# A hybrid attention and retention layer on 8 cores: transposes by DMA replaced by transposes on TensorE and a second, transposed copy of the input

## The chip, the cores and the metric

The kernel runs on one Trainium2 chip, on 8 cores at once, each with its own part of the work and no exchange between them. The metric is device time in microseconds (us) of the slowest core, the median of three runs.

## The reference

One decoder layer on x (4 sequences, 8192 tokens, 1024 features, float32), cut to its core:

```
h = rmsnorm(x, norm_g)                       # r(token) = rsqrt(mean(x*x) + eps)
aq, ak, av, az, rq, rk, rv, rz = split(h @ w_in)   # 512,128,128,512,256,256,512,512 columns
a = sliding_window_attention(aq, ak, av, sinks) * silu(az)   # 8 heads, 2 kv heads, dim 64, window 128
r = groupnorm(retention(rotate(rq), rotate(rk), rv)) * silu(rz)
#   per chunk of 128: o = (q k^T * decay) v + (q * q_dec) state;  state = state*decay + k^T v
x = x + concat(a, r) @ w_out
return rmsnorm(x, final_g)
```

## The kernel before

Each core takes half a sequence: 32 chunks of 128 tokens (NM = 32). Since the retention state comes from the half ahead, each core first runs a **prefix** of 32 chunks (NP = 32) that only builds that state (a core with a first half runs it on zeros). Each engine has a program of its own; the order is written out by hand, and semaphores tie the engines together. All DMAs are issued by SyncE, in order; each later step of its queue stands behind the waits of the steps ahead.

**Prefix**, for tile i: ScalarE squares the rows (`square_x`, L612), GpSimd takes the power (`row_scale`, L1091), VectorE scales the rows to bf16 (`rows`, L788), TensorE transposes them (`transposes`, L365), VectorE or ScalarE evicts them to hT (`evict_rows`, L797 and L627), TensorE makes the retention keys (`prefix_keys`, L346 with 256 columns), VectorE rotates them pair by pair (L822 to L826, with a table that GpSimd makes at L1103), and `prefix_state` (L381) adds k^T h to four PSUM banks, five tiles behind the transposes. Meanwhile 16 pieces of the weights come in and are cast to bf16 by ScalarE (`cast_rest`) and VectorE (`centred_values`, L806 to L812). Seven slots hold x (NX), three hold weights (NST).

**Transition**: `project(0)`, the last states, the transposes of the accumulated state (L550) and its product with the value weights (L558).

**Main part**, iteration t on TensorE: `scores(t)` (L474), `project(t+1)` (queries and keys by feature L352, the rest by token L346), norms by ones (L438, L441), `retention_scores(t)` (L484), `state(t)` (L518), `gates(t+1)` (L346 with Wb), `values(t)` (L495), `retention_out(t)` (L508, L510), `output(t-2)` (L540). Three DMA transposes per iteration go through SyncE's queue: rows to hT (`rows_transposed`), rotated q and k to qkT (`qk_transposed`), mix to mixT (`mix_transposed`). VectorE ends an iteration with `residual(t-2)` and `retention_mix(t)` (L951); ScalarE has the exponentials, the squares and the evictions; GpSimd has the band mask (L1110) and the powers. A bank of the ring of four is used again only when VectorE or ScalarE has read it (`ring_bank`).

Of the kernel before, what the change touches and what calls it, by code (L numbers as in the profile page):

```python
# [16 lines left out]
D = 1024  # L17
# [10 lines left out]
A_RV, A_AK, A_AV, A_RQ, A_RK = 0, 512, 640, 768, 1024  # L28
B_AQ, B_AZ, B_RZ = 0, 512, 1024
# [8 lines left out]
NPE = 2  # L38
# [17 lines left out]
    + ["tp", "kp", "akav_p", "g", "gt", "gf", "aq", "nkp", "akav", "rqrk", "rvp", "nq", "scT", "az", "rz", "nk", "sc0", "sc1",
       "pv", "orr", "kv", "o0", "o1", "mt"]
# [16 lines left out]
def build_program(NP, NM):  # L74
# [7 lines left out]
    x_d = dram("x_all", [NT * CH, D], F32)  # L82
    cs_d = dram("cs_pre", [128, NP * 64], F32)
# [24 lines left out]
    g_col = sb("g_col_s", [128, 8], F32)  # L108
    vmean = sb("vmean", [128, 4], F32)
# [12 lines left out]
    sinks2 = sb("sinks2", [128, 8], F32)  # L122
# [5 lines left out]
    stat = slots("stat", 4, [128, 4], F32)  # L128
    hm = slots("hh", 2, [128, D], BF16)
# [12 lines left out]
    dkt = sb("dkt", [128, NP * 4], F32)  # L142
    PT = [[sb(f"PT{i}_{u}", [128, 1024], BF16) for u in range(2)] for i in range(2)]
# [11 lines left out]
    Sbf = slots("Sbfp", 2, [128, 2, 128], BF16)  # L155
# [8 lines left out]
    ring = hm + PT[0] + [mixT[0]] + mix + [mixT[1]]  # L164
# [4 lines left out]
    def hh(c):  # L169
        return ring[c % NHS] if c < NP else hm[(c - NP) % 2]  # L170
# [34 lines left out]
    def sp_program(e):  # L205
        w = Passed(e)

        def load_x(c):
            if c >= NX:
                if c - NX < NP:  # L210
                    w.wait_ge(s["hh_d"], c - NX + 1)
                else:
                    w.wait_ge(s["yy1"], c - NX - NP + 1)
            e.dma_start(out=xs[c % NX][:, 0:D], in_=x_d[c * CH:(c + 1) * CH, :]).then_inc(s[f"xl{c % NX}"], 16)

        def load_w(n):
# [5 lines left out]
            elif n < 18:  # L222
                kb, part = (n - 2) // 2, (n - 2) % 2
# [5 lines left out]
        def free_stage(n):  # L229
            if n < 2:  # L230
                w.wait_ge(s["wk"], 4 * (n + 1))
            elif n < 18:
                kb, part = (n - 2) // 2, (n - 2) % 2
                if part == 0:
                    w.wait_ge(s["wv"], kb + 1)
                    w.wait_ge(s["wa"], 2 * (kb + 1))
                else:
                    w.wait_ge(s["wb"], kb + 1)
            else:
                w.wait_ge(s["wo"], n - 18 + 1)  # L240
# [8 lines left out]

        e.dma_start(out=ident_bf[:, :], in_=idb_d[:, :]).then_inc(s["ident"], 16)  # L250
# [9 lines left out]
        load_w(2)  # L260
        nw = 3
        for c in range(5, NP + NPE):
            load_x(c)
            if c % 2 == 0 and nw < 18:
                load_w(nw)
                nw += 1
            if c == 12:
                e.dma_start(out=gate_all[:, 1024:2048], in_=cs_d[:, 1024:2048]).then_inc(s["cs1"], 16)
            if c == 28:
                for i, (t, d) in enumerate(((gn_col[:, 0:4], gn_d), (sinks, snk_d), (cdtab, cd_d), (masks, msk_d),  # L270
                                            (causal, cz_d), (fg_rep, fg_d))):
                    e.dma_start(out=t[:, :], in_=d[:, :]).then_inc(s[f"late{i}"], 16)
        while nw < 20:
            load_w(nw)
            nw += 1
        load_tb(NP)
        load_x(NP + 2)
        load_tb(NP + 1)
        load_x(NP + 3)
        load_tb(NP + 2)  # L280

        def rows_transposed(c):
            w.wait_ge(s["hh_a"], c - NP - NPE + 1)
            w.wait_ge(s["rz"], c - 2 - NP + 1)
            e.dma_start_transpose(out=hT[c % 2][:].rearrange("p (k t) -> p k t", k=8), in_=hh(c)[:]).then_inc(s[f"th{c % 2}"], 16)

        def qk_transposed(m):
            w.wait_ge(s["qkb"], NP // 2 + m + 1)
            if m >= 2:
                w.wait_ge(s["orr"], m - 1)  # L290
            e.dma_start_transpose(out=qkT[m % 2][:], in_=qkp[m % 2]).then_inc(s[f"tq{m % 2}"], 16)

        def mix_transposed(m):
            w.wait_ge(s["mixr"], m + 1)
            if m >= 2:
                w.wait_ge(s["o1"], m - 1)
            e.dma_start_transpose(out=mixT[m % 2][:].rearrange("p (k t) -> p k t", k=8), in_=mix[m % 2][:]).then_inc(
                s[f"tm{m % 2}"], 16)

        def store(m):  # L300
            w.wait_ge(s["fin"], m + 1)
            e.dma_start(out=out_d[m * CH:(m + 1) * CH, :], in_=yy[m % 2][:, 0:D]).then_inc(s[f"st{m % 2}"], 16)

        qk_transposed(0)
        rows_transposed(NP + 2)
        for n in range(20, 26):
            load_w(n)
        for t in range(NM):
            if t >= 1:
                mix_transposed(t - 1)  # L310
            if t + 4 < NM:
                load_x(NP + t + 4)
            if t + 3 < NM:
                load_tb(NP + t + 3)
            if t + 1 < NM:
                qk_transposed(t + 1)
            if t >= 3:
                store(t - 3)
            if t + 3 < NM:
# [14 lines left out]
    def pe_program(e):  # L334
        w = Passed(e)

        def rows_of(c):
            if c < NP + NPE:
                w.wait_ge(s["hTe_d"], n_hte(c, True))
                w.wait_ge(s["hTe_a"], n_hte(c, False))  # L340
            else:
                w.wait_ge(s[f"th{c % 2}"], 16 * ((c - NP - NPE) // 2 + 1))
# [13 lines left out]
        def transposes(c):  # L356
            w.wait_ge(s["hh_d"], c + 1)
# [10 lines left out]
        def prefix_keys(c):  # L368
# [6 lines left out]
            by_token(b[:, (c % 2) * 256:(c % 2 + 1) * 256], Wa, A_RK, 256, c).then_inc(s["kp"], 1)  # L375
# [14 lines left out]
        for i in range(NP + 1):  # L390
# [5 lines left out]
        w.wait_ge(s["wa"], 16)  # L396
# [3 lines left out]
        transposes(NP + 1)  # L400

        def project(j):
            c = NP + j
            b = ring_bank(j, 0)
            rows_of(c)
            if j == 0:
                w.wait_ge(s["wb"], 8)
            else:
                w.wait_ge(s["gaz"], j)
            for q in range(4):  # L410
                last = by_feature(b[:, q * 128:(q + 1) * 128], Wb, B_AQ + q * 128, c)
            last.then_inc(s["aq"], 1)
            if j == 0:
                w.wait_ge(s["sqk"], 1)
                w.wait_ge(s["rotw"], NP // 2)
                e.matmul(bank[7][:, 0:128], lhsT=ones_bf[:], rhs=sqk[:], start=True, stop=True).then_inc(s["nkp"], 1)
                rows_of(NP + 1)
# [861 lines left out]
```

## Time and profile before

| what | value |
|---|---|
| median of 3 runs | 657.73 us (656.84 to 657.81) |
| the profiled execution | 654.2 us |
| its span on the slowest core | 652.7 us (8 cores: 648.6 to 652.7) |
| TensorE busy | 586.6 us (90%) |
| VectorE, ScalarE, GpSimd busy | 480.5, 380.4, 195.4 us |
| DMA | 102.06 MB, mean 156 GB/s |

The span runs from the first to the last instruction. The busy times are shares of the whole; the kernel has a prefix, a main part and a tail with different limits, so they are to be read by stretch.

### The profile page before, as it was taken

How to read it: one execution, taken by the hardware profiler on the slowest of the kernel's cores; microseconds unless marked ns; L12 is line 12 of the kernel's file. 1: busy time of each engine (PE TensorE's matmuls, PEld its weight loads, DVE VectorE, ACT ScalarE, POOL GpSimd, SP SyncE). 2: the span in 40 equal slices, each digit the busy share in tenths (PEclk: the TensorE clock that was granted, in tenths of full speed). 3: DMA queues.
4: the chain of work that ended last, by engine and by line, in shares of the span. 5: the costliest groups of instructions: out<-in, count | busy, mean ns of one | idle time of the engine just before them, and what ended most of it. 6: DMA issues, size and time to landing. Idle time of an engine off the chain costs nothing.

```text
span 652.7 us, 15618 instructions; the slowest of 8 cores (648.6 to 652.7 us)
## 1 busy us (share of the span) xinstructions
PE 586.6 (90%) x4925; PEld 360.7 (55%) x4999; DVE 480.5 (74%) x990; ACT 380.4 (58%) x664; POOL 195.4 (30%) x253
## 2 busy tenths in 40 slices
PE   0588698797899999999999999999999999999974
PEld 0356466554555556655555666655555655556631
DVE  1679887656677777877777777787777778777774
ACT  2767656468666555665555666666665665654431
POOL 3645342003222222222222333333223222222230
PEclk9989888999899999999999999999999999999996
DMA  8999996455645775555565655466575546754212
GB/s 187 346 307 313 300 297 226 153 171 133 153 104 131 138 138 146 146 134 140 133 131 130 130 131 130 130 131 144 125 142 164 141 131 136 133 114 101 71 50 97
DMA packets 122193, 102.06 MB, mean 156 GB/s; under 512 B 101376, under 2 KB 101760, under 8 KB 122112
## 3 DMA queue, kind: packets, MB, share of 16 engines
q1 hardware_dynamic: 122112, 101.06, 60.7%
q8 instruction: 42, 0.69, 0.4%
q14 instruction: 39, 0.32, 0.2%
HBM read 59.88 MB, written 16.78 MB: 117 GB/s over the span
## 4 chain that ended last, share of the span: by engine, by line
PE 80%; DVE 8%; issue 5%; DMA 4%; ACT 2%; SPq 1%; DVEq 1%; POOL 0%; POOLq 0%; ACTq 0%
PE ps L346 37%; PE ps L540 17%; PE ps L352 10%; PE ps L474 4%; DMA xs<-x_all 3%; PE ps L495 2%; PE ps L381 2%; DVE rotu L822 1%; DVE hT L797 1%; PE ps L484 1%; PE ps L438 1%; DMA qkT<-qkp 1%; PE ps L510 1%; DVE rotw L823 1%; PE ps L518 1%
## 5 line engine op out<-in xcount | busy, mean ns | idle before, releaser
L346 PE MATMUL ps<-Wa,hT 128*128 128x512 bf16 (+2 forms) x1000 | 166.1, 315 | 23.4 <-DVE hT L797 21.7
L346 PEld LDWEIGHTS ps<-Wa,hT 128*128 128x128 bf16 x1032 | 88.6, 99 | 80.1 <-issue 23.6
L683 ACT ACTIVATE PT<-ps,negC 128x1024 bf16<-128x1024 f32 x64 | 70.9, 1108 | 87.2 <-PE ps L474 87.2
L1118 POOL TENSOR_TENSOR gns<-gns,neghalf 128x4 f32<-128x4 f32 x32 | 32.5, 1016 | 291.4 <-DVE gns L946 291.4
L346 PE MATMUL ps<-Wb,hT 128*128 128x512 bf16 x511 | 115.8, 379 | 0.4 <-ACT rv L672 0.4
L540 PE MATMUL ps<-Wo,mixT 128*128 128x512 bf16 x482 | 111.8, 385 | 2.7 <-DVE mixT L1060 1.2
L1110 POOL TENSOR_SCALAR_AFFINE_SELECT PT<-PT 128x1024 bf16<-128x1024 bf16 x63 | 80.8, 1302 | 29.1 <-ACT PT L683 28.7
L540 PEld LDWEIGHTS ps<-Wo,mixT 128*128 128x128 bf16 x512 | 49.3, 99 | 56.2 <-issue 4.8
L346 PEld LDWEIGHTS ps<-Wb,hT 128*128 128x128 bf16 x512 | 48.7, 98 | 53.7 <-issue 0.8
L612 ACT ACTIVATE junk<-xs 128x1025 bf16<-128x1025 f32 x64 | 68.6, 1072 | 15.0 <-DMA xs<-x_all 13.4
L1091 POOL TENSOR_TENSOR stat<-stat,neghalf 128x1 f32<-128x1 f32 x64 | 40.2, 628 | 119.9 <-ACT junk L612 116.5
L677 ACT ACTIVATE gate<-ps 128x512 f32<-128x512 f32 x64 | 38.1, 597 | 63.0 <-PE ps L346 63.0
L822 DVE TENSOR_TENSOR rotu<-ps,tb 128x512 f32<-128x512 f32 x48 | 33.2, 692 | 50.1 <-PE ps L346 48.9
L352 PEld LDWEIGHTS ps<-hT,Wb 128*128 128x128 bf16 x1024 | 61.0, 99 | 7.4 <-issue 0.6
L352 PE MATMUL ps<-hT,Wb 128*128 128x128 bf16 x1024 | 63.6, 221 | 0.0
L970 DVE SCALAR_TENSOR_TENSOR yy<-yy,stat,fg_rep_s 128x1024 f32<-128x1024 f32 (+1 forms) x33 | 41.0, 1245 | 7.6 <-POOL stat L1125 7.6
L847 DVE CAST kTa<-ps 64x128 bf16<-64x128 f32 x66 | 19.1, 289 | 35.8 <-PE ps L346 34.6
L859 DVE SCALAR_TENSOR_TENSOR gate<-gate,ps 128x512 f32<-128x512 f32 x64 | 43.4, 678 | 1.7 <-ACT gate L677 1.7
L960 DVE TENSOR_TENSOR yy<-ps,xs 128x512 f32<-128x512 f32 x64 | 41.0, 681 | 3.0 <-PE ps L540 3.0
L711 ACT ACTIVATE junk<-yy 128x1025 bf16<-128x1025 f32 x32 | 33.8, 1058 | 13.0 <-DVE yy L960 13.0
L474 PE MATMUL ps<-aqT,kTa 128*128 128x512 bf16 x127 | 33.7, 383 | 5.3 <-DVE mix L922 4.8
L672 ACT ACTIVATE rv<-ps 128x512 bf16<-128x512 f32 x32 | 19.1, 597 | 27.3 <-PE ps L346 27.3
(118 smaller groups left out, 913.2 us busy)
## 6 DMA issues: line engine op xcount, KB each, us to landing
xs<-x_all SPq DMA_DIRECT2D x64, 512.0 KB, 8.0
out<-yy SPq DMA_DIRECT2D x31, 512.0 KB, 2.9
wstage<-w_r SPq DMA_DIRECT2D x16, 640.0 KB, 9.2
tb<-tabs SPq DMA_DIRECT2D x32, 256.0 KB, 4.0
wstage<-w_o SPq DMA_DIRECT2D x8, 512.0 KB, 4.4
wstage<-w_k SPq DMA_DIRECT2D x2, 512.0 KB, 7.3
gate<-cs_pre SPq DMA_DIRECT2D x2, 512.0 KB, 11.8
fg_rep_s<-fg_rep SPq DMA_DIRECT2D x1, 512.0 KB, 9.7
```

What stands on the lines that cost most here:

```text
L346: last = e.matmul(out, lhsT=hT[c % 2][:, kb * 128:(kb + 1) * 128], rhs=W[:, kb, w0:w0 + n], start=(kb == 0), stop=(kb == 7))
L352: last = e.matmul(out, lhsT=W[:, kb, w0:w0 + 128], rhs=hT[c % 2][:, kb * 128:(kb + 1) * 128], start=(kb == 0), stop=(kb == 7))
L474: last = e.matmul(b, lhsT=kTa[slot][g][:], rhs=aqT[m % 2][:], start=not masked, stop=True)
L540: last = e.matmul(b, lhsT=mixT[m % 2][:, kb * 128:(kb + 1) * 128], rhs=Wo[:, kb, half * 512:(half + 1) * 512], start=(kb == 0), stop=(kb = ...
L612: e.activation(out=junk[:, 0:D + 1], in_=xs[sx][:, 0:D + 1], func=AF.Square, accum_out=stat[st][:, 0:1]).then_inc(s["sqx"], 1)
L683: e.activation(out=PT[m % 2][blk][:], in_=two(pairs(m)[blk]), func=AF.Exp, bias=negC[m % 2][:, 0:1], scale=ATT_SCALE).then_inc(s["exp0"] i ...
L822: e.tensor_tensor(out=u4, in0=src, in1=cC.unsqueeze(2).to_broadcast([128, 8, 2, 32]), op=ALU.mult).then_inc(s["rotu"], 1)
L859: e.scalar_tensor_tensor(out=o, in0=o, scalar=1.0, in1=ring_bank(j, 6 + gi), op0=ALU.add, op1=ALU.mult).then_inc(s["gaz"] if gi == 0 else ...
L960: e.tensor_tensor(out=yy[m % 2][:, half * 512:(half + 1) * 512], in0=ring_bank(m + 3, 8 + half), in1=xs[(NP + m) % NX][:, half * 512:(half ...
L970: e.scalar_tensor_tensor(out=y[:, a:z], in0=y[:, a:z], scalar=stat2[m % 2][:, 2:3], in1=fg_rep[:, a:z], op0=ALU.mult, op1=ALU.mult).then_i ...
L1091: e.tensor_tensor(out=st[:, 2:3], in0=st[:, 0:1], in1=neghalf[:, 0:1], op=ALU.pow).then_inc(s["rstd"], 1)
L1110: e.affine_select(out=p, in_=p, pattern=[[0, 8], [-sgn, 128]], compare_op=op, fill=0.0, base=0, channel_multiplier=sgn).then_inc(s["sel"], 1)
```

## The change

The normalization factor r is no longer applied to the rows ahead of the products. The host hands in a second input, x_t, which holds the main part's rows transposed (float32); GpSimd casts it to bf16 as hT (`transposed_rows`). r comes behind the products: as ScalarE's `scale` for values, rv and tanh; in the rotation's tables (`scaled_table` on GpSimd); by a tile Rb, r along the free axis, for queries and keys by feature. Rb is made by a DMA that writes r to DRAM (`store_r`) and one that reads it back for all partitions (`load_r`). In the prefix, rows are only cast (GpSimd from tile 3 on), and 1/sum of squares goes into the key table (`norm_squared`, `key_scale`).

Mix and the rotated q and k are transposed by TensorE (`mix_transposes`, `query_key_transposes`) and evicted by ScalarE (`evict_mix`, `evict_queries_keys`). The keys are kept once per half of the partitions with zeros in the other half (`kTp`), and so is the state (`Sbf`). Queries are evicted by VectorE. The decay of the state is multiplied by GpSimd (`decayed_state`). The weights come in another order, so that the transition can begin without the gates' weights, and four pieces (14 to 17) are loaded behind the prefix. The tail transposes the last mix in two halves, and the last two output tiles get slots of their own.

```diff
+        def load_r(c):
+            n = c - NP + 1
+            w.wait_ge(s[f"rs{n % 2}"], 16 * (n // 2 + 1))
...
+            e.dma_start(out=Rb[n % 3][:, :], in_=r_d[n:n + 1, :].partition_broadcast(128)).then_inc(s[f"rl{n % 3}"], 16)
...
-            e.dma_start_transpose(out=qkT[m % 2][:], in_=qkp[m % 2]).then_inc(s[f"tq{m % 2}"], 16)
...
-            e.dma_start_transpose(out=mixT[m % 2][:].rearrange("p (k t) -> p k t", k=8), in_=mix[m % 2][:]).then_inc(
...
+        def query_key_transposes(j):
+            p = ring_bank(9).bitcast(BF16)
+            w.wait_ge(s["qkb"], NP // 2 + j + 1)
+            w.wait_ge(s["Mk"], j + 2)
+            for i in range(4):
+                last = e.transpose(p[:, i * 128:(i + 1) * 128], qkp[j % 2][:, i * 128:(i + 1) * 128], ident_bf[:])
+            last.then_inc(s["qkt"], 1)
...
+        def rows(c):
+            w.wait_ge(s[f"xl{c % NX}"], 16 * (c // NX + 1))
+            if c >= NHS:
+                w.wait_ge(s["g"], c - NHS + 1)
+            e.tensor_copy(out=hh(c)[:], in_=xs[c % NX][:, 0:D]).then_inc(s["hh_p"], 1)
...
+        def norm_squared(p):
+            q = 2 * p % 8
+            if p >= 4:
+                w.wait_ge(s["dkr"], p - 3)
+            w.wait_ge(s["sqx"], 2 * p + 2)
+            e.reciprocal(out=rr[:, q:q + 2], in_=ssq[:, q:q + 2]).then_inc(s["rr"], 1)
...
             c = NP + j
-            b = ring_bank(j, 0)
+            b = ring_bank(0)
             rows_of(c)
-            if j == 0:
-                w.wait_ge(s["wb"], 8)
+            if j >= 1:
+                w.wait_ge(s["grz"], j)
```

Three places of the order. First, TensorE in one iteration of the main part, from `output` on (ps is PSUM, aqT the queries, kTa the attention keys). Before:

```order
L540 MATMUL ps<-Wo,mixT 128x512 x16
L474 MATMUL ps<-aqT,kTa_0 128x512
L474 MATMUL ps<-aqT,kTa_1 128x512
...
L352 MATMUL ps<-hT,Wb 128x128 x32
L352 MATMUL ps<-hT,Wa 128x128 x8
L346 MATMUL ps<-Wa,hT 128x128 x8
L346 MATMUL ps<-Wa,hT 128x512 x16
L438 MATMUL ps<-sqq,ones_bf 128x512
L441 MATMUL ps<-sqk,ones_bf 128x128
L484 MATMUL ps<-qkT 128x128 x4
L518 MATMUL ps<-rv,qkp 128x128 x4
L346 MATMUL ps<-Wb,hT 128x512 x16
```

The same place now:

```order
L549 MATMUL ps<-ident_bf_s,qkp 128x128 x4
L640 MATMUL ps<-Wo,mixT 128x512 x16
...
L415 MATMUL ps<-hT,Wa 128x128 x40
L409 MATMUL ps<-Wa,hT 128x128 x8
L409 MATMUL ps<-Wb,hT 128x512 x8
L409 MATMUL ps<-Wa,hT 128x512 x8
L496 MATMUL ps<-sqq,ones_bf 128x512
L499 MATMUL ps<-sqk,ones_bf 128x128
L586 MATMUL ps<-qT,kTp 128x128 x4
L618 MATMUL ps<-rv,qkp 128x256 x2
L528 MATMUL ps<-ident_bf_s,mix 128x128 x8
L409 MATMUL ps<-Wb,hT 128x512 x16
```

Twelve transposes of 128x128 came in (L549 and L528); the rest is the same work in the same order.

Second, TensorE in the transition, from the keys of the last prefix tile on. Before:

```order
L346 MATMUL ps<-Wa,hT 128x512 x16
L438 MATMUL ps<-sqq,ones_bf 128x512
L441 MATMUL ps<-sqk,ones_bf 128x128
L381 MATMUL ps<-mix,PT_1 128x512 x8
L381 MATMUL ps<-mixT,PT_1 128x512 x4
L346 MATMUL ps<-Wb,hT 128x512 x16
L550 MATMUL ps<-ident_bf_s,yy 128x128 x16
```

Now:

```order
L409 MATMUL ps<-Wa,hT 128x512 x8
L496 MATMUL ps<-sqq,ones_bf 128x512
L499 MATMUL ps<-sqk,ones_bf 128x128
L444 MATMUL ps<-mix,PT_1 128x512 x8
L444 MATMUL ps<-mixT,PT_1 128x512 x4
L651 MATMUL ps<-ident_bf_s,yy 128x128 x16
L659 MATMUL ps<-Wa,yy 128x256 x16
...
L409 MATMUL ps<-Wb,hT 128x512 x24
L549 MATMUL ps<-ident_bf_s,qkp 128x128 x4
```

All that needs Wb (24 matmuls) moved behind the first state and `scores(0)`.

Third, GpSimd in the prefix (tb is the key table, stat the norm, hh, mix, mixT and PT_0 slots of one ring of row tiles). Before:

```order
L1091 TENSOR_TENSOR stat<-stat,neghalf 128x1 x2
L1103 TENSOR_TENSOR tb<-gate,dkt 128x256 x2
L1091 TENSOR_TENSOR stat<-stat,neghalf 128x1 x2
L1103 TENSOR_TENSOR tb<-gate,dkt 128x256 x2
```

Now:

```order
L1298 CAST mixT<-xs 128x1024
L1298 CAST hh<-xs 128x1024
L1340 TENSOR_TENSOR tb<-gate,dkr 128x256 x2
L1298 CAST hh<-xs 128x1024
L1298 CAST mix<-xs 128x1024
L1340 TENSOR_TENSOR tb<-gate,dkr 128x256 x2
```

The powers left this stretch, and a cast of 1024 elements per tile took their place.

## Rows read from the trace of the kernel before

**Rows 1.** The page: span, and busy time of each engine.

```profile
span 652.7 us, 15618 instructions; the slowest of 8 cores (648.6 to 652.7 us)
PE 586.6 (90%) x4925; PEld 360.7 (55%) x4999; DVE 480.5 (74%) x990; ACT 380.4 (58%) x664; POOL 195.4 (30%) x253
```

**Rows 2.** Windows: stretch, length, busy PE, PEld, DVE, ACT, POOL, clock, DMA.

```profile
64.00:88.00 24.00, 18.66 (x142) 12.88 (x143) 19.91 (x35) 15.33 (x24) 11.60 (x18) 0.86 0.98 300
178.00:609.00 431.00, 428.10 (x3652) 257.27 (x3706) 335.31 (x724) 257.63 (x464) 126.38 (x136) 1.00 0.58 132
```

**Rows 3.** Waits of PE: for whom, us in total, times, longest.

```profile
PE ps L346 <- DVE hT L797: 21.7, 12, 4.2
PE ps L365 <- DVE hh L788: 18.7, 2, 16.9
PE ps L474 <- DVE mix L922: 4.8, 2, 2.5
```

**Rows 4.** Timeline of PE in the prefix: start, us, what, idle before.

```profile
22.80 1.86 PE L346 MATMUL ps<-Wa,hT 128*128 128x256 bf16 x8 [2.06 <-DVE hT L797]
35.80 1.06 PE L365 MATMUL ps<-ident_bf_s,mix 128*128 128x128 bf16 x8
...
112.62 0.61 PE L365 MATMUL ps<-ident_bf_s,mixT 128*128 128x128 bf16 x8
...
118.74 0.61 PE L352 MATMUL ps<-hT,Wa 128*128 128x128 bf16 x8
```

**Rows 5.** DMA view, 0 to 16 us and 16 to 112 us.

```profile
DMA packets 1199, 2.93 MB, mean 183 GB/s; under 512 B 382, under 2 KB 509, under 8 KB 1199
...
DMA packets 8028, 29.30 MB, mean 305 GB/s; under 512 B 1154, under 2 KB 1411, under 8 KB 8017
```

**Rows 6.** Timeline of PE behind the transition, with scores(1) and scores(2).

```profile
136.10 1.95 PE L352 MATMUL ps<-hT,Wb 128*128 128x128 bf16 x32
...
154.76 1.29 PE L474 MATMUL ps<-aqT,kTa 128*128 128x512 bf16 x4 [2.53 <-DVE mix L922]
...
170.18 1.50 PE L474 MATMUL ps<-aqT,kTa 128*128 128x512 bf16 x3 [2.29 <-DVE mix L922]
```

**Rows 7.** Chain that ended last: the 16 transposes of the state, and an output's start.

```profile
135.37 0.89 PE ps L550 x16
...
604.11 0.05 issue
```

**Rows 8.** Timeline of PE in the tail, from scores(31).

```profile
622.95 1.03 PE L474 MATMUL ps<-aqT,kTa 128*128 128x512 bf16 x4
...
637.82 0.75 PE L593 MATMUL ps<-ident_bf_s,mix 128*128 128x128 bf16 x8 [3.46 <-DVE mix L951]
639.72 6.19 PE L540 MATMUL ps<-Wo,mixT 128*128 128x512 bf16 x16 [1.15 <-DVE mixT L1060]
```

**Rows 9.** GpSimd's instructions by line: ns min, median, max.

```profile
L1110 POOL TENSOR_SCALAR_AFFINE_SELECT PT<-PT x63: 1091/1097/1547, 147.9 to 626.4; 128x1024 bf16<-128x1024 bf16 x63
...
L1103 POOL TENSOR_TENSOR tb<-gate,dkt x32: 607/612/1091, 18.4 to 102.0; 128x256 f32<-128x256 f32 x32
```

**Rows 10.** Groups by line: busy, mean ns, idle before and releaser.

```profile
L822 DVE TENSOR_TENSOR rotu<-ps,tb 128x512 f32<-128x512 f32 x48 | 33.2, 692 | 50.1 <-PE ps L346 48.9 <-POOL tb L1103 1.0 <-issue 0.2
L621 ACT ACTIVATE hh<-xs,stat 128x1024 bf16<-128x1024 f32 x30 | 34.2, 1139 | 1.3 <-POOL stat L1091 1.3
L661 ACT ACTIVATE aqT<-ps 128x512 bf16<-128x512 f32 x32 | 18.9, 590 | 2.8 <-PE ps L352 2.6
L704 ACT ACTIVATE Sbfp<-Sst 128x256 bf16<-128x256 f32 x32 | 13.1, 408 | 0.0
L627 ACT ACTIVATE hT<-ps 128x1024 bf16<-128x1024 bf16 x11 | 11.2, 1020 | 20.6 <-PE ps L365 20.6
L825 DVE TENSOR_TENSOR PT<-rotu,rotw 128x256 bf16<-128x256 f32 x16 | 7.4, 466 | 1.7
L788 DVE TENSOR_SCALAR mix<-xs,stat 128x1024 bf16<-128x1024 f32 x8 | 5.9, 747 | 0.0
```

More of the change, by code:

```diff
@@ L82, in build_program @@
     x_d = dram("x_all", [NT * CH, D], F32)
+    xT_d = dram("x_t", [NM * CH, D], F32)
+    r_d = dram("r_row", [NM + 1, CH], F32, kind="Internal")
     cs_d = dram("cs_pre", [128, NP * 64], F32)
@@ L253, in sp_program @@
         load_w(1)
-        load_x(0)
         load_x(1)
-        e.dma_start(out=gate_all[:, 0:1024], in_=cs_d[:, 0:1024]).then_inc(s["cs0"], 16)
         e.dma_start(out=dkt[:, :], in_=dk_d[:, :]).then_inc(s["dkt"], 16)
-        for c in range(2, 5):
+        load_cs(0)
+        for c in range(2, NP + 2):
             load_x(c)
[L260 to L272, printed above, removed]
@@ L277, in sp_program @@
+        store_r(NP - 1)
+        load_r(NP - 1)
+        store_r(NP)
+        load_r(NP)
+        load_w(14)
+        load_tb(NP)
+        load_w(15)
+        load_xT(NP + 1)
+        load_w(16)
+        store_r(NP + 1)
+        load_w(17)
+        for i, (t, d) in ((2, (cdtab, cd_d)), (3, (masks, msk_d)), (4, (causal, cz_d))):
+            e.dma_start(out=t[:, :], in_=d[:, :]).then_inc(s[f"late{i}"], 16)
+        load_r(NP + 1)
         load_x(NP + 2)
         load_tb(NP + 1)
+        load_xT(NP + 2)
@@ L304, in sp_program @@
[L304 to L307, printed above, removed]
+            e.dma_start(out=out_d[m * CH:(m + 1) * CH, :], in_=rows_out(m)[:, 0:D]).then_inc(s[f"st{m % 2}"], 16)
         for t in range(NM):
-            if t >= 1:
-                mix_transposed(t - 1)
             if t + 4 < NM:
@@ L388, in key_value @@
             by_token(b[:, 128:256], Wa, A_AV, 128, c).then_inc(done, 1)
-        for i in range(NP + 1):
+        for i in range(NP):
             if i >= 5:
@@ new lines, in last_transposes @@
+        def last_transposes(part, b):
+            if part == 0:
+                w.wait_ge(s["mixa"], NM)
+                w.wait_ge(s["exp0"], NM)
+            else:
+                w.wait_ge(s["mixr"], NM)
+                w.wait_ge(s["gg"], NM)
+            pb = b.bitcast(BF16)
+            for kb in range(4 * part, 4 * part + 4):
+                last = e.transpose(pb[:, kb * 128:(kb + 1) * 128], mix[(NM - 1) % 2][:, kb * 128:(kb + 1) * 128], ident_bf[:])
+            last.then_inc(s["mt"], 1)
@@ L776, in act_program @@
                 e.activation(out=fg_rep[:], in_=fg_rep[:], func=AF.Copy, scale=math.sqrt(D)).then_inc(s["fgs"], 1)
-        for m in range(NM - 3, NM):
-            square_y(m)
+        w.wait_ge(s["mt"], NM)
+        w.wait_ge(s["o1"], NM - 2)
+        e.activation(out=mixT[(NM - 1) % 2][:, 0:512], in_=bank[pairs(NM - 1)[0] + 1].bitcast(BF16)[:, 0:512],
+                     func=AF.Copy).then_inc(s["mixTe"], 1)
+        square_y(NM - 3)
+        square_y(NM - 2)
+        square_y(NM - 1)
     def dve_program(e):
@@ L1046, in dve_program @@
         t = NM - 1
+        causal_scores(t)
         finish(t - 3)
-        causal_scores(t)
-        residual(t - 2)
         denominator(t)
@@ L1245, in _core_inputs @@
     d["x_all"] = np.ascontiguousarray(np.concatenate([pre, main], 0), dtype=np.float32)
+    d["x_t"] = np.ascontiguousarray(main.reshape(NM, CH, 8, 128).transpose(0, 3, 2, 1)).reshape(NM * CH, D)
     d["cs_pre"], d["dk_pre"] = _prefix_tables(pos0[:NP])
```

750 lines of the change are left out of this document (464 added, 286 removed).

## The prediction

> **What bounds the kernel now.** I read the page first: TensorE is busy 90% of the span, the others have room [rows 1]. The windows say where the missing tenth lies: from 178 to 609 us TensorE is busy 428.1 of 431 us, VectorE 335 (12.1 us per iteration), ScalarE 258 (9.3), GpSimd 126 (4.6) [rows 2]. So the main part is bound by TensorE's instruction stream and nothing else. From scores(2) at 170.18 us to scores(31) at 622.95 us there are 29 iterations, 15.61 us each [rows 6, 8].
>
> The prefix is another matter. TensorE's waits are nearly all there: 21.7 us in 12 waits for VectorE's evictions, 18.7 us for the first scaled rows [rows 3]. From 64 to 88 us VectorE is busy 19.9 of 24 us, the DMA engines 98% of the time, and TensorE runs at a mean granted clock of 0.86, since it falls back to the lower level after some of these waits [rows 2]. The DMA view gives the supply: 2.9 MB until 16 us, then 305 GB/s until 112 us [rows 5]. The transposes of tile 5 start at 35.80 us, those of tile 31 at 112.62: 2.95 us per tile; the last prefix keys end at 118.74 [rows 4]. DMA and VectorE bound this part together. In the tail TensorE waits 3.5 us for the last mix, and the 16 products behind it take 6.2 us, at the low clock [rows 8].
>
> **What the change adds to the main part.** TensorE gets 12 transposes of 128 columns per iteration. The 16 of the same kind in the transition took 0.89 us [rows 7], 0.0556 each, so 0.67 per iteration and 19.3 us over the 29 iterations. The other matmuls move the same columns in fewer or equal instructions. The two new groups have a wait of their own; such a seam shows as 0.05 us of issue [rows 7], and may be hidden by matmuls in flight: 0 to 2.9 us over 58 seams, of which I take the middle, 1.5. That TensorE's stretch hides no more is plain, as it idles 2.9 us in 431 [rows 2].
>
> The others must fit into 16.3 us. VectorE takes over the eviction of the queries (0.69, as L822) and about 0.2 for state and keys: 13.0 us. ScalarE loses the rows (1.14) and the queries (0.59), gets the eviction of mixT (1.02), three small evictions of q and k and one more state copy (0.41 each), and 0.3 for a second square: 10.5 us [rows 10]. GpSimd gets a cast of 1024 elements, a table scaling of 512 and a product of 256 (0.61). The trace has no cast there. From below: the band mask, 1024 bf16 elements with one input, takes 1.10 us; from above: 256 elements with two inputs take 0.61, hence 2.4 for 1024 [rows 9]. One input and 1024 elements is the nearer likeness: 1.1 us, and GpSimd comes to about 7.
>
> By the Trainium skill, GPSIMD Engine Reference, section 3.1, a tight loop there needs about 1.8 cycles per element, which would make the cast an estimated 1.5 us, and the page's rule is to keep elementwise work on VectorE; section 4.1 calls one-input operations roughly line-rate, which the 1.10 us row bears out.
>
> I then laid one iteration by rows, T being the start of scores. The queries' products of the next iteration now wait for the second gate on VectorE (`grz`), before it was the first. VectorE reaches that gate at T+15.4, and it is wanted at T+17.1. mixa is there at T+14.1 for T+16.3; the transposed q and k are evicted by T+14.3 for T+18.9; Rb is asked for more than an iteration ahead. All slacks are over 1.5 us, so no wait is added and TensorE stays the bound.
>
> **Front.** The aim is the start of scores(2), at 170.18 before [rows 6].
> - Start. x(0) now is the first load and its rows wait for no norm, so the first keys start when their weights are cast, near 14 us, not 22.8 [rows 4]. That matters only if the stream can follow.
> - Stream. 32 tiles of x (16.8 MB), the keys' weights (1.05), ten pieces (6.55), tables (1.1) and one tile of x_t (0.5) stand in the queue until x(31): 26.0 MB. 16 + (26.0 - 2.9)/0.305 = 91.7 us [rows 5], 2.6 us per tile against 2.95.
> - VectorE loses 0.75 us of scaling per tile [rows 10]; TensorE needs about 2.2 per tile at full clock. GpSimd needs 1.1 + 0.6 per tile. All can follow 2.6.
> - `norm_squared` holds VectorE's queue until x three tiles ahead is squared, so three tiles of about 2.2 us are left at 91.7 + 1.3. The last keys end at about 100.5, 18 us earlier than 118.7.
> - Transition. The r round trips (two DMAs in sequence, some 2 us each, behind the loads in the queue) end near 103 and are wanted from 102 to 105. rv(0) ends near 107. Only then can piece 14 be cast and piece 17 be asked for; it is cast at about 115. States, transposes, first state and scores(0) fill TensorE until 114.7. Gates(0) and the q/k transposes then end at 120.5.
> - Two short iterations follow, without output: 24 us of work and 4 to 5 of waits for mixa, as before (2.53 and 2.29 [rows 6]). scores(2) starts near 149.5.
>
> Such a hand-laid front leaves out small stalls; I add 2.5 us: 152.0, a gain of 18.2. Its bounds are 149 (nothing missed) and 162 (2.95 us per tile stays).
>
> **Tail.** From scores(31) to the end it is 29.7 us. Now the first half of mix is transposed once the attention part stands, `causal_scores` goes ahead of `finish`, and only four transposes and eight products are left behind the last `retention_mix`. Laid by the same rows the last residual ends at 18.6 and not 23.8: a gain of 5 (bounds 3 and 6).
>
> **Sum.** 652.7 - 18.2 + 19.3 + 1.5 - 5.0 = 650.3, that is 2.4 us less. The profiled execution took 654.2, 3.5 under the median of 657.7; I subtract the 2.4 from the median: 655.3 us.
>
> **Rivals.**
> - *The front goes as laid, or better* (scores(2) at 149, seams hidden): 5 us less, 650. For it: the stages have 10 to 20% of room each. Against: cold stretches of TensorE's clock.
> - *GpSimd paces the prefix, and the kernel is slower.* Place: the casts of tiles 3 to 31. GpSimd instructions stretch by 0.45 to 0.48 us when VectorE is in their way (1.10 to 1.55, 0.61 to 1.09 [rows 9]). Two sums of 0.47 per pair and a share of `centred_values` give some 0.6 us per tile: 1.1 + 0.6 + 0.6 = 2.3, under 2.6. With a cast of 1.5 it would be 2.7, with 2.0 it would be 3.2 and the last keys would end near 114: only 4 to 5 us of the front gain are left, and 657.7 - 4.5 + 20.8 - 5 = 669. It decides from a cast of about 1.5 us on. The Trainium skill, SBUF — State Buffer, section Who interferes with whom, says that a VectorE operation with two SBUF inputs and a GpSimd operation that reads SBUF exclude each other; the stretched maxima agree.
> - *The transition stalls*: SyncE stands at the r round trips while loads of the gates' weights wait behind it, and TensorE waits 4 us more for Wb: 659. For it: piece 17 is asked for last and its time is only just enough.
> - *The main part gets a wait*: the `grz` wait is missed by 0.4 us each iteration, some 12 us: 667. Against: 1.7 us of slack.
> - *The transposes fill gaps*: main part stays at 15.61, 635. The idle of 2.9 us in 431 all but excludes it [rows 2].
>
> **Chances.** As forecast (652 to 658.5) 0.40, front as laid 0.20, GpSimd 0.18, transition 0.11, new main wait 0.09, no cost 0.02. Within 0.2% (1.3 us, about what a measurement of this kernel can tell) lies some of the forecast and of the transition's case: 0.15. Faster: 0.50; slower: 0.35. The range reaches from the good front, 648, to the milder GpSimd and wait cases, 667; the forecast's own is 652 to 658.5.
>
> **What would show it.** Main iterations of 16.3 us with TensorE at 99%; new L528 and L549 groups of about 0.056 us per transpose; the last prefix keys near 100 us; casts of 1.1 us on GpSimd; scores(2) near 152 us; some 25 us from scores(31) to the end. The forecast is wrong if the tiles still come every 2.95 us, if a wait for Wb or Rb of several us stands in the transition, or if an iteration is over 16.5 us.

## The result, and the profile after

The changed kernel takes **971.1 us** (median of 4 runs, 959.6 to 980.6) where the kernel before takes 657.3 (655.6 to 657.8, measured beside it): a ratio of **1.472, 95% interval 1.458 to 1.486**. The forecast was 655.3 us, at most 667. One thing for the numbers further down: in many runs of the kernels made for this study some cores were granted 0.81 of TensorE's clock for some 165 us and ended 26 us behind the others, so where a few us matter, cores that kept the full clock (mean 0.97 or more) are compared; such cores of the kernel before took 646 to 658 us.

The page of the changed kernel: span, busy time of each engine, DMA packets, and the chain that ended last.

```profile
span 971.9 us, 16779 instructions; the slowest of 8 cores (942.3 to 971.9 us)
PE 675.5 (70%) x5158; PEld 404.2 (42%) x5233; DVE 509.9 (52%) x1024; ACT 435.7 (45%) x784; POOL 303.8 (31%) x351
...
DMA packets 38390, 96.69 MB, mean 99 GB/s; under 512 B 8992, under 2 KB 13600, under 8 KB 38304
...
DMA 65%; issue 18%; SPq 10%; PE 4%; DVE 2%; POOL 0%; ACT 0%; DVEq 0%; POOLq 0%; ACTq 0%
DMA r_row<-rst 56%; DMA xs<-x_all 7%; SPq L294 3%; DMA tb<-tabs 2%; SPq L260 2%; PE ps L640 2%; SPq L305 1%; PE ps L409 1%; SPq L319 1%; SPq L311 1%; PE ps L444 0%; SPq L74 0%; SPq L368 0%; SPq L270 0%; SPq L273 0%
```

TensorE fell from 90% of the span [rows 1] to 70%, and no other engine took its place. The chain names one DMA for 56% of the span: `r_row<-rst`, the write of a tile's 128 factors r, 512 bytes in all. Its waits on SyncE (us in total, times, longest):

```profile
SPq L74 <- DMA r_row<-rst: 511.8, 26, 24.8
SPq L74 <- DVE yy L1162: 43.1, 4, 16.9
```

26 waits of 19.7 us on average (12.7 to 19.3 on the other cores), on the queue through which every load and store of the kernel is issued. The chain in the middle of the main part (start, us, what) shows one of them:

```profile
501.14 0.78 SPq L294
...
502.01 21.46 DMA r_row<-rst
...
523.59 0.32 SPq L319
```

The timeline of SyncE over the same stretch (start, us, what):

```profile
502.01 0.85 SPq L311 DMA_DIRECT2D r_row<-rst  x1
523.59 0.32 SPq L319 DMA_DIRECT2D Rb<-r_row  x1
526.89 0.98 SPq L311 DMA_DIRECT2D r_row<-rst  x1
550.60 0.32 SPq L319 DMA_DIRECT2D Rb<-r_row  x1
```

The write is issued at 502.01 and the broadcasting read behind it at 523.59, 21.6 us later; the next pair takes 23.7. Between a read and the next write lie 3.3 us, in which SyncE issues all other loads of an iteration. So an iteration is 25 us long and not 16.3, and SyncE's queue is what sets it.

TensorE's waits have many names and little of the cause (us in total, times, longest):

```profile
PE ps L608 <- DVE scD L1082: 77.5, 20, 15.0
PE ps L496 <- ACT sqq L762: 35.6, 19, 7.1
PE ps L415 <- issue: 23.7, 9, 6.3
```

These stand where [rows 3] had the prefix's evictions. They name the VectorE or ScalarE instruction in between, which itself waits for Rb or for tables: VectorE idles 93.2 us in 26 waits for Rb. Windows of the stretches of [rows 2] and of the main part (columns as there):

```profile
64.00:88.00 24.00, 21.71 (x195) 15.73 (x198) 22.77 (x43) 17.57 (x26) 17.78 (x21) 1.00 0.98 323
...
112.00:170.00 58.00, 15.12 (x82) 8.27 (x85) 6.26 (x16) 13.32 (x19) 2.61 (x2) 0.59 0.50 78
400.00:500.00 100.00, 74.27 (x545) 42.66 (x554) 53.82 (x108) 44.38 (x84) 30.94 (x32) 0.86 0.60 77
```

In the prefix TensorE does more than before (21.7 of 24 us against 18.7 [rows 2]) and at the full clock. Then the first write of r starts at 95.5 us, and from 112 to 170 TensorE is busy 15 of 58 us. The loss begins with the first use of r and never before. What the DMA engines do meanwhile is seen best from 113 to 131 us, when SyncE stands behind the second write (DMA view: packets, and the queue's share of the 16 engines):

```profile
DMA packets 289, 0.08 MB, mean 5 GB/s; under 512 B 160, under 2 KB 288, under 8 KB 288
...
q1 hardware_dynamic: 288, 0.07, 8.9%
```

Almost nothing moves, and still the 512 bytes take 18.9 us (issued at 112.09, the read at 131.02). In the main part the 400 to 500 window is different: the engines count as 60% busy and move 77 GB/s. The kernel before had 58% with 132 GB/s [rows 2], but it also has the DMA transposes; the run without the write, further down, is the like case, and there 34% go with 116 GB/s.

### The profile page after: what moved, and what is told of

Read it like the earlier page. It is cut to its first block, busy times and chain, and to the rows that moved or that the text cites. A ratio compares the mean times of both kernels' runs of the same rounds, so it can differ in the third digit from the quotient of the medians.

```text
span 971.9 us, 16779 instructions; the slowest of 8 cores (942.3 to 971.9 us)
## 1 busy us (share of the span) xinstructions
PE 675.5 (70%) x5158; PEld 404.2 (42%) x5233; DVE 509.9 (52%) x1024; ACT 435.7 (45%) x784; POOL 303.8 (31%) x351
## 4 chain that ended last, share of the span: by engine, by line
DMA 65%; issue 18%; SPq 10%; PE 4%; DVE 2%; POOL 0%; ACT 0%; DVEq 0%; POOLq 0%; ACTq 0%
DMA r_row<-rst 56%; DMA xs<-x_all 7%; SPq L294 3%; DMA tb<-tabs 2%; SPq L260 2%; PE ps L640 2%; SPq L305 1%; PE ps L409 1%; SPq L319 1%; SPq L311 1%; PE ps L444 0%; SPq L74 0%; SPq L368 0%; SPq L270 0%; SPq L273 0%
## 5 line engine op out<-in xcount | busy, mean ns | idle before, releaser
L409 PE MATMUL ps<-Wb,hT 128*128 128x512 bf16 (+1 forms) x993 | 220.4, 373 | 38.3 <-ACT rv L782 17.9
L409 PEld LDWEIGHTS ps<-Wb,hT 128*128 128x128 bf16 x1024 | 100.6, 103 | 131.9 <-issue 61.0
L1162 DVE SCALAR_TENSOR_TENSOR yy<-yy,stat,fg_rep_s 128x1024 f32<-128x1024 f32 x30 | 38.5, 1283 | 140.3 <-POOL stat L1362 140.3
L415 PE MATMUL ps<-hT,Wa 128*128 128x128 bf16 x1288 | 86.7, 230 | 25.2 <-issue 23.7
L415 PEld LDWEIGHTS ps<-hT,Wa 128*128 128x128 bf16 x1288 | 82.0, 103 | 35.7 <-issue 31.6
L409 PE MATMUL ps<-Wa,hT 128*128 128x128 bf16 (+1 forms) x519 | 84.3, 308 | 13.4 <-ACT sqq L762 13.4
L805 ACT ACTIVATE gate<-ps,rst 128x512 f32<-128x512 f32 x64 | 43.8, 686 | 75.1 <-PE ps L409 74.0
L1317 POOL TENSOR_SCALAR tb<-tb,rst 128x512 f32<-128x512 f32 x32 | 50.8, 1587 | 75.1 <-DMA tb<-tabs 75.0
L1026 DVE TENSOR_TENSOR aqT<-ps,Rb 128x512 bf16<-128x512 f32 x32 | 22.1, 691 | 86.9 <-DMA Rb<-r_row 77.5
L409 PEld LDWEIGHTS ps<-Wa,hT 128*128 128x128 bf16 x520 | 43.1, 102 | 45.3 <-issue 16.9
## 6 DMA issues: line engine op xcount, KB each, us to landing
tb<-tabs SPq DMA_DIRECT2D x32, 256.0 KB, 11.3
```

Source lines behind the costliest of these rows:

```text
L409: last = e.matmul(out, lhsT=hT[c % 2][:, kb * 128:(kb + 1) * 128], rhs=W[:, kb, w0:w0 + n], start=(kb == 0), stop=(kb == 7))
L415: last = e.matmul(out, lhsT=W[:, kb, w0:w0 + 128], rhs=hT[c % 2][:, kb * 128:(kb + 1) * 128], start=(kb == 0), stop=(kb == 7))
L805: e.activation(out=gate[j % 2][:, gi * 512:(gi + 1) * 512], in_=ring_bank(7 + gi), func=AF.Tanh, scale=r_col(NP + j)).then_inc(s["tanh"], 1)
L1162: e.scalar_tensor_tensor(out=y[:, a:z], in0=y[:, a:z], scalar=stat2[m % 2][:, 2:3], in1=fg_rep[:, a:z], op0=ALU.mult, op1=ALU.mult).then_i ...
L1317: e.tensor_scalar(out=tb[tbx(c)], in0=tb[tbx(c)], scalar1=r_col(c), scalar2=None, op0=ALU.mult).then_inc(s["tbr"], 1)
```

## The experiments

Two questions: does the write stop SyncE alone, or also the DMA engines; and what about it is slow. A third came up later: what the change is worth without it.

**The write taken out.** Left out: q and k are scaled by a constant row and not by r.

```
 def store_r(c):
     w.wait_ge(s["rstd"], n + 1)
-    e.dma_start(out=r_d[n:n + 1, :].rearrange("o t -> t o"), in_=r_col(c))...
 def load_r(c):
-    w.wait_ge(s[f"rs{n % 2}"], 16 * (n // 2 + 1))
-    e.dma_start(out=Rb[n % 3][:, :], in_=r_d[n:n + 1, :].partition_broadcast(128))...
+    e.dma_start(out=Rb[n % 3][:, :], in_=cd_d[n:n + 1, 0:CH].partition_broadcast(128))...
```

> The changed kernel without the DMA that writes r to DRAM; Rb is read by the same broadcasting DMA from a row of a constant input (positive, of r's order), at the same place of the queue. Left out: the true factor r on queries and keys by feature. Theory A (the write's completion, 16 to 24 us after its issue, holds SyncE's queue, and nothing else in the change costs much): the time falls to what was forecast for the whole change, 648 to 662 us, with iterations of 16.3 us. Theory B (the read with its 128 descriptors, or the third input stream, is what costs): stays above 800 us.

Median 686.5 us, 663.4 in the run in which all cores kept the clock (653 to 662 us per core). The broadcasting read is still there 33 times. So the write, and the wait for it, are worth 308 of the 314 us lost. On core 3 of the profiled run (656.0 us), timeline of TensorE:

```profile
157.16 0.59 PE L574 MATMUL ps<-aqT,kTa 128*128 128x512 bf16 x2 [2.25 <-DVE mix L1111]
...
587.78 0.38 PE L494 MATMUL ps<-sqq,ones_bf 128*128 128x512 bf16 x1
604.00 0.38 PE L494 MATMUL ps<-sqq,ones_bf 128*128 128x512 bf16 x1
...
629.43 1.03 PE L574 MATMUL ps<-aqT,kTa 128*128 128x512 bf16 x4
```

scores(2) starts at 157.2, an iteration takes 16.22 us (604.00 - 587.78; 16.29 as the mean of the 29), scores(31) starts at 629.4 and the end is 26.6 us behind it. Apart from the wait for a short write, this run is the kernel that the prediction had in mind, and the section below measures its steps here. Its window over the stretch of [rows 2]:

```profile
178.00:609.00 431.00, 431.00 (x3772) 263.30 (x3770) 364.73 (x719) 299.23 (x557) 210.98 (x216) 1.00 0.34 116
```

**The read one iteration later.** Complete computation; in SyncE's loop `load_r` takes the row whose write was issued an iteration earlier.

```
-            if t + 3 < NM:
-                load_r(NP + t + 3)
+            if t + 2 < NM:
+                load_r(NP + t + 2)
```

> The changed kernel with each read of r put one iteration later in SyncE's queue, behind the next tile's write; nothing is left out. Theory A1 (only the wait in the queue costs; the write itself harms nobody): each write has over 16 us to complete, iterations fall to 17 to 19 us and the kernel to 690 to 740 us. Theory A2 (the writes also occupy the DMA engines, so that the loads behind them come late): iterations stay above 21 us, kernel above 800 us.

967.2 us (one run), as slow as the changed kernel. Waits of SyncE, and the DMA view from 300 to 400 us with the loads of x in it (the last figure is the median from issue to landing):

```profile
SPq L74 <- POOL rst L1301: 260.8, 31, 21.3
...
SPq L74 <- DMA r_row<-rst: 54.2, 4, 17.3
```

```profile
DMA packets 3439, 7.60 MB, mean 76 GB/s; under 512 B 896, under 2 KB 1411, under 8 KB 3430
...
xs<-x_all SPq DMA_DIRECT2D x3, 512.0 KB, 10.5
```

SyncE waits for the write for 54 us now, not 512, and nothing is gained. It still stands, 261 us for the next r, but that r comes from a tile of x whose load lands after 10.5 us (4.0 in the kernel before). So the wait for the write in SyncE's queue is not the whole loss (A1 fell), and the late loads speak for A2, that the write keeps the DMA engines themselves. The next run shows it without any such wait.

**The kernel before with such a write added.** One write of 128 x 4 bytes per iteration, 29 in all, for which nothing waits until the kernel ends.

```
             if t + 3 < NM:
                 load_tb(NP + t + 3)
+                w.wait_ge(s["ebias"], 1)
+                e.dma_start(out=r_d[t:t + 1, :].rearrange("o t -> t o"), in_=neghalf[:, 0:1]).then_inc(s["rsx"], 16)
```

> The kernel before, with one added DMA per iteration for the first 29: 128 values of 4 bytes from 128 partitions to one row of 512 bytes in DRAM, for which nobody waits until the end. Theory A1 (the write only delays whoever waits for it): 655 to 665 us. Theory A2 (it occupies the DMA engines that loads, stores and DMA transposes need): 750 us and more, with loads landing after 10 us in place of 4.

887.5 us (2 runs, 882.3 and 892.8), 230 more, 7.9 per write. The cores differ (777 to 881 us in the profiled run), and what follows is from its slowest core. DMA issues from 300 to 400 us (count, KB each, median us to landing), first of the kernel before, then with the write:

```profile
xs<-x_all SPq DMA_DIRECT2D x7, 512.0 KB, 4.0
...
mixT<-mix SPq DMA_TRANSPOSE x7, 3.0
```

```profile
xs<-x_all SPq DMA_DIRECT2D x4, 512.0 KB, 16.0
...
hT<-hh SPq DMA_TRANSPOSE x4, 23.7
mixT<-mix SPq DMA_TRANSPOSE x4, 18.0
```

A load of 512 KB lands after 16.0 us and not 4.0 (5.0 to 11.5 on the other cores), and the transposes of mix after 18.0 and not 3.0. Nothing else of the change is in this kernel, no read of the row either, and nothing waits for the write: what is queued on the same DMA engines is held up by it (A2).

**The values farther apart.** As many pieces, as small, with the same waits on SyncE, but 512 bytes apart in DRAM, then 64, 16 and 8. Left out: Rb is read from a constant row, as in the first run.

```
-    r_d = dram("r_row", [NM + 1, CH], F32, kind="Internal")
+    r_d = dram("r_row", [NM + 1, CH * 128], F32, kind="Internal")      # 128, 16, 4, 2 floats apart
-            e.dma_start(out=r_d[n:n + 1, :].rearrange("o t -> t o"), in_=r_col(c))...
+            e.dma_start(out=r_d[n:n + 1, :].rearrange("o (t x) -> t (o x)", x=128)[:, 0:1], in_=r_col(c), ...)...
```

> The changed kernel with the 128 values of r written 512 bytes apart in DRAM, each on a line of its own; SyncE waits for them as before, but the read takes a constant input's row (left out: the true factor on queries and keys). Theory C1 (writes into one and the same 512 bytes are put one behind another, about 0.12 us each): with separate lines the write completes in 3 to 5 us and the kernel takes 650 to 680 us. Theory C2 (128 descriptors of 4 bytes are slow wherever they go): it stays above 900 us.

> As the run with r's values 512 bytes apart (Rb read from a constant row, so the true factor is left out of q and k), but the values 64 bytes apart: 8 of them share 512 bytes. If the pieces stand in each other's way only within 64 bytes, a write takes 2 to 3 us as there and the time is 685 to 690 us, or about 660 at the full clock. If it is a stretch of 512 bytes within which they queue, 8 pieces share one, 16 stretches: the write takes a time between the 2.7 us and the 21 us, nearer to 2.7 if each stretch has its own queue (8 x 0.12 = 1 us), and the run is below 720.

> As the runs with the values of r spread (Rb from a constant row, so the true factor is left out of q and k), with the values 16 bytes apart: 4 of them share 64 bytes, 32 share 512. With 512 and 64 bytes between them a write landed in 2.2 and 2.4 us (median), with 4 bytes in 16 to 24. If they queue within 64 bytes, 4 of them take about a quarter of the 16's time, 4 to 6 us, and the run stays below 720 us. If they queue within 512 bytes, 32 pieces at 0.117 us would be 3.8 us over the 2.3, and the run comes out alike; if the writes near one another anywhere in a row queue, it is 16 us again and over 900.

> As the runs with the values of r spread (Rb from a constant row, so the true factor is left out of q and k), with the values 8 bytes apart: 8 of them share 64 bytes, 64 share 512. 16 bytes apart, 4 to a 64-byte line, a write landed in 2.9 us (median); 4 bytes apart, 16 to a line, it took 16 to 24. If what costs is the number of pieces in a line, in proportion, 8 of them take 8 to 12 us and the run is slower than 700 us by some tens. If it costs only when pieces touch one another (4-byte neighbours), the write lands in about 3 us and the run stays at about 687.

| apart | values in 64 bytes | SyncE's wait for a write, mean of each core | write to landing, median of each core | time |
|---|---|---|---|---|
| 512 B | 1 | 1.6 to 2.7 us | 1.7 to 2.9 us | 687.1 (cores at full clock 654 to 661) |
| 64 B | 1 | 1.8 to 2.8 | 1.5 to 2.9 | 686.3 (655 to 662) |
| 16 B | 4 | 2.2 to 3.0 | 2.4 to 3.4 | 687.4 (655 to 666) |
| 8 B | 8 | 3.7 to 7.8 | 4.9 and 6.3 (given for two cores) | 714.1 (one run) |
| 4 B (the changed kernel) | 16 | 12.7 to 19.7 | 16 to 22 (from issue to the read behind it) | 971.1 |

The means are worked out from the waits of SyncE; two of those rows, 16 bytes apart on core 3 (2.3 us a wait) and 8 bytes apart on the slowest core (6.5):

```profile
SPq L74 <- DMA r_row<-rst: 59.5, 26, 7.8
```

```profile
SPq L74 <- DMA r_row<-rst: 168.8, 26, 11.7
```

Small descriptors as such cost little: 128 of them, 512 bytes apart, land in 1.7 to 2.9 us (C2 fell). What costs is that they land close together (C1). At 64 bytes apart eight values share 512 bytes, and nothing is lost; the loss comes between 16 and 8 bytes, and roughly triples from 8 to 4. It is not in proportion to the values in 64 bytes: four were expected to take 4 to 6 us and took 2.4 to 3.4, eight were expected to take 8 to 12 and took 4.9 and 6.3 where a landing is given. That writes into a common short stretch take turns would fit all five rows, but how long that stretch is they do not say: with the spacing the whole row of 128 values shrinks too, from 64 KB to 512 bytes, and no run keeps one and changes the other. Whether the DMA engines or the memory make them take turns was not tried either. That the first four rows have Rb from a constant row is no rival: the run before them has no read at all, and a run below reads back a row that was just written.

**r spread by TensorE.** Complete computation, no DMA of r at all: GpSimd scales the identity by r, TensorE multiplies ones by it, VectorE evicts the row.

```
+    e.tensor_scalar(out=dg[n % 3][:], in0=ident_bf[:], scalar1=r_col(c), scalar2=None, op0=ALU.mult)...      # GpSimd
+    e.matmul(out, lhsT=ones_bf[:], rhs=dg[n % 3][:], start=True, stop=True)...                               # TensorE
+    e.tensor_copy(out=Rb[n % 3][:], in_=b)...                                                                # VectorE
```

> The changed kernel, complete, with the round trip of r taken out of the DMA queues: GpSimd multiplies the identity by r (a 128x128 diagonal in bf16), TensorE multiplies ones by it (one matmul of 128 columns a tile), VectorE copies the product into Rb. If the writes of r are the whole loss, cores that run at the full clock come near the 656 to 662 us of the run without the writes, with some 0.055 us of TensorE, 0.2 to 0.4 of VectorE and 0.6 to 1.1 of GpSimd more in an iteration, neither of which bounds it: 655 to 665 us. If something else in the change had been hidden under the stalls (the tables scaled by GpSimd, the masks that come late), it stays over 675.

664.3 us in the run in which all cores kept the clock, 688.5 median; cores at the full clock 655 to 663. The forecast 655 to 665 holds, and an iteration grew by what one matmul of 128 columns costs, from 16.22 to 16.27. This is the change as it was meant, and it is about 1% slower than before: 664.3, in the one run of 4 in which all cores kept the clock, against 656.3.

**One row of 512 bytes.** Complete computation. The row made by TensorE is written from one partition and read back by the changed kernel's broadcasting read; the round trip stays, in the main part one iteration later in SyncE's queue, and the 4-byte pieces go.

```
-            e.dma_start(out=r_d[n:n + 1, :].rearrange("o t -> t o"), in_=r_col(c))...
+            e.dma_start(out=r_d[n:n + 1, :], in_=Rt[n % 3][0:1, :])...
```

> The round trip of r through DRAM kept, with the same broadcasting read behind it, but what is written is one row of 512 bytes out of one partition (made by TensorE as in the run with r by TensorE) instead of 128 pieces of 4 bytes. If the 4-byte pieces into one 512-byte row are the cause, each write takes 2 to 3 us and the run comes to 657 to 680 us. If any write and read back through DRAM in SyncE's queue costs a stall of some 20 us, it stays over 900.

674.0 us with all cores at the full clock (666 to 673 per core). Waits of SyncE on core 1, for the row to be made and for its write:

```profile
SPq L74 <- DVE Rt L1046: 213.3, 32, 21.9
...
SPq L74 <- DMA r_row<-Rt: 6.7, 5, 2.1
```

A row written in one piece holds SyncE 1.3 us a wait, at most 2.1 (3.2 on another core). The 10 us over the run before it lie ahead of scores(2), which starts at 166.2 and not 156.4. Up to there SyncE stands 45.5 us for the row to be made (`Rt`) and 5.8 us for its write, so the 10 us come with the way the row is made and ordered here; they were not taken apart further. The spread write is the better measure of the round trip's place: 512 bytes apart and waited for as in the changed kernel, with r straight from its column, scores(2) starts at 158.5 (core 2), 1.3 us behind the run without the write:

```profile
158.45 0.59 PE L576 MATMUL ps<-aqT,kTa 128*128 128x512 bf16 x2 [2.25 <-DVE mix L1113]
```

**The mix by DMA again.** The run with r by TensorE, with the mix of all tiles but the last two transposed by DMA.

```
+        def mix_transposed(m):
+            w.wait_ge(s["mixr"], m + 1)
+            e.dma_start_transpose(out=mixT[m % 2][:].rearrange("p (k t) -> p k t", k=8), in_=mix[m % 2][:])...
-            if t >= 1:
-                mix_transposes(t - 1, ring_bank(6))
```

> The run with r by TensorE, and the mix transposed by DMA again for all tiles but the last two, so 8 of the 12 added transposes of an iteration leave TensorE. In the run without the writes an iteration was TensorE-bound at 16.22 us, and one transpose took 0.0556 us: 8 x 0.0556 x 28 = 12.5 us less, 643 to 650 us at the full clock, below the 657 of before. Rival: the transposing DMA is late for the output matmuls (it took 3.0 us alone) or lets TensorE idle at the seams, then 655 to 665.

660.1 us at best, cores at the full clock 653 to 664, ratio 1.010 to the kernel before with interval 1.005 to 1.014: a miss, 8 fewer transposes saved 0.12 us an iteration (16.15), not 0.445. Timeline of TensorE (start, us, what, idle before), first with the transposes, then without:

```profile
246.91 0.38 PE L619 MATMUL ps<-rv,qkp 128*128 128x256 bf16 x2
247.13 0.61 PE L528 MATMUL ps<-ident_bf_s,mix 128*128 128x128 bf16 x8
247.57 3.62 PE L399 MATMUL ps<-Wb,hT 128*128 128x512 bf16 x16
```

```profile
247.60 0.38 PE L628 MATMUL ps<-rv,qkp 128*128 128x256 bf16 x2
248.14 3.61 PE L408 MATMUL ps<-Wb,hT 128*128 128x512 bf16 x16 [0.16 <-ACT rv L793]
```

The gates' products come 0.66 us behind the start of the state's with transposes between them, and 0.54 without. They reuse the bank of rv, which ScalarE has just begun to evict. The transposes had stood in front of a wait.

**That bank made free.** The first gate product goes to the bank that the mix transposes left empty.

```
-            w.wait_ge(s["rv"], j + 1)
-            by_token(ring_bank(7), Wb, B_AZ, 512, c)...
+            w.wait_ge(s["rotw"], NP // 2 + j + 1)
+            by_token(ring_bank(6), Wb, B_AZ, 512, c)...
```

> The run with the mix by DMA saved only 0.12 us an iteration instead of 0.445: the transposes had stood where TensorE otherwise waits for ScalarE to evict rv, whose bank the next gate product reuses (0.16 us of idle time before it in each of 31 iterations). Here that product goes into the bank that the mix transposes have left empty. If the bank was the wait, an iteration falls from 16.15 to about 15.83 us, and 29 x 0.32 = 9.3 us less than that run give 645 to 651 us, below before's 656. Rival: the idle time moves to the next reader (the attention outputs, or the output product that now waits for the gate), then an iteration stays above 16.05 and the time at 655 to 660.

Timeline of TensorE on core 6, the same product in two iterations:

```profile
231.23 0.38 PE L503 MATMUL ps<-sqq,ones_bf 128*128 128x512 bf16 x1
...
247.06 0.38 PE L503 MATMUL ps<-sqq,ones_bf 128*128 128x512 bf16 x1
```

An iteration is 15.83 us, to the hundredth what was expected, and cores at the full clock took 645 to 655 us, some 2 less than cores of the kernel before (medians 649.7 and 652.1). But the whole chip took 679.8 us (median of 8, 677.0 at least), ratio 1.035 with interval 1.032 to 1.037: in none of the 8 runs did all cores keep the clock. As a kernel for the chip none of the versions beats the one before.

## Why the prediction was wrong

**The step that failed** is in the transition: "The r round trips (two DMAs in sequence, some 2 us each, behind the loads in the queue) end near 103", and for the main part "Rb is asked for more than an iteration ahead". The 2 us for the write came from no row. As it stands in the diff the write is 128 pieces of 4 bytes that land side by side; it takes 16 to 22 us from issue to the read behind it and holds up the other loads, and 33 of them are issued. That is worth 308 us, and it turned a TensorE-bound iteration of 16.3 us into one of 25 us that SyncE's queue and the DMA engines set. The same bytes 512 apart take about 2 us, in one piece 1.3 us a wait. I had priced a DMA by its bytes and its fixed time, and had not looked at how the pieces lie at the target. The read was undersized too, but that cost little: it lands after 3.8 us in the run with one row and after 6.2 in the changed kernel, not 2.

The nearest rival, "SyncE stands at the r round trips", had the right place and a price of 4 us, once. It took the stall for a matter of order in the queue. The second and the third run show that it is more: with the wait moved or with none at all the loads are late.
The other steps, measured in the run without the write (core 3) and, where it is named, in the changed kernel:

- *Main part, transposes and seams*: forecast 15.61 + 0.67 + 0.05, so 16.3 us an iteration. Measured 16.22 (mean of the 29: 16.29), with TensorE busy 431.0 of 431 us. Right. "The transposes fill gaps" was given 0.02 and is false for all 12 as a sum, but the run with the mix by DMA shows where it is half true: a transpose's cost depends on what stands behind it.
- *The other engines*: VectorE forecast 13.0 us an iteration, measured 364.73 / 431 x 16.22 = 13.7; ScalarE 10.5, measured 11.3; GpSimd about 7, measured 7.9. None paces. `grz` adds no wait: right.
- *The cast on GpSimd*: forecast 1.1 us. Measured 1.03, so the band mask was the right likeness, and GpSimd does not pace the prefix. The table scaling, for which "about 7" leaves 0.7 (4.6 + 1.1 + 0.61 + 0.7), takes 1.57: an fp32 operation with a factor per partition is dearer here than a cast of twice its elements. GpSimd had the room for it.

Rows of the changed kernel for both: ns min, median, max.

```profile
L1298 POOL CAST hh<-xs x8: 1032/1040/1534, 19.9 to 85.5; 128x1024 bf16<-128x1024 f32 x8
...
L1317 POOL TENSOR_SCALAR tb<-tb,rst x32: 1565/1572/1874, 141.0 to 917.9; 128x512 f32<-128x512 f32 x32
```

- *Last prefix keys*: forecast 100.5 us; 101.4, and 103.6 in the changed kernel, against 118.7 [rows 4]. Right.
- *Front*: forecast scores(2) at 152.0, a gain of 18.2. Measured 157.2, a gain of 13.0; mis-sized by 5. The q/k transposes end at 123.6 (123.20 + 0.39) and not at 120.5, and the two short iterations behind them take 33.6 us where 29 were laid; the 2.5 us kept for small stalls cover a third of these 7.7. In the two iterations 2.2 us are a wait for the second gate that I had not laid, and 1.5 the low clock behind a wait for mixa, the attention half of the mix (granted 0.59 from 141.35 to 145.20 us, 1.00 around 125.79): the same 40 products take 2.39 us at 125.79 and 3.90 at 141.35. Timeline of TensorE there:

```profile
125.79 2.39 PE L413 MATMUL ps<-hT,Wa 128*128 128x128 bf16 x40 [2.21 <-DVE gate L1048]
...
140.03 0.59 PE L574 MATMUL ps<-aqT,kTa 128*128 128x512 bf16 x2 [2.24 <-DVE mix L1111]
140.79 0.77 PE L574 MATMUL ps<-aqT,kTa 128*128 128x512 bf16 x2 [0.17 <-issue]
141.35 3.90 PE L413 MATMUL ps<-hT,Wa 128*128 128x128 bf16 x40
```

- *Tail*: forecast 5 us less, bounds 3 and 6; measured 26.6 against 29.7, so 3.1.

With the measured sizes the sum is 652.7 - 13.0 + 19.5 (472.27 us from scores(2) to scores(31), not 452.77) - 3.1 = 656.1, core 3 has 656.0. So apart from the write the forecast's sum comes out 3 us slower and not 2 faster: the front gave 5 us less than laid. That sum sets core 3 against the slowest core of the kernel before; over all cores at the full clock the medians are 658.4 and 652.1, 6 us slower. The direction of the forecast would have been missed even so.

## What to carry to other kernels

Before a DMA is put at "two microseconds", write down how its pieces lie at the target: 128 elements of 4 bytes from 128 partitions into one row are 128 writes side by side. Turn such a column into a row on TensorE (one matmul of 128 columns, 0.05 us of an iteration here, and a product on GpSimd and a copy on VectorE, which had room) or keep the values at least 16 bytes apart, where they cost no more here than at 512. And a work item that is taken off the bounding engine gives back only what its successor doesn't wait for anyway: look at the wait that it covers first.

## What the runs showed of the hardware

- A write of 128 x 4 bytes, side by side in DRAM, takes 16 to 22 us (medians of the cores; 18.9 on otherwise almost idle DMA engines), and delays what other loads are queued on them: a 512 KB load from 4.0 to 16.0 us on the slowest core. At 8 bytes apart the wait is 3.7 to 7.8 us, from 16 bytes on 1.6 to 3.0.
- The engines' busy share does not tell this case from real work: 60% at 77 GB/s in the changed kernel, 34% at 116 GB/s in the same kernel without the write. The bytes have to be read beside it.
- GpSimd: a bf16 cast of 128x1024 fp32 takes 1.03 us; a multiplication of 128x512 fp32 by a value per partition 1.57; the 128x128 diagonal in bf16 up to 1.46.
